# Rotating the second layer's queries and keys inside the projections that produce them

## What was changed

The rotation's phase for the second layer is gone. `latent_up` loads the tables behind the key and value weights, keeps six banks for the jobs and two for the swap products, and puts one swap product behind the jobs 12, 17, 22, 27 and 32 (counted from 0). VectorE multiplies by the sines ahead of the job that follows, and adds the cosines ahead of the job three later; GpSimd multiplies by the cosines. `krT` is the first tile turned, then the four of `qrT`.

```diff
-def latent_up(tr, cqT, ckvT, qnT, qrT, knT, v, wn, wr, q_loaded):
+def latent_up(tr, cqT, ckvT, qnT, qrT, knT, krT, v, wn, wr, q_loaded):
...
-    NB = 8
+    NB = 6
+    FIRST, APART = MH + MH // 2, 5
...
+    rotating = [krT[:, NCTX:T]] + [qrT[:, i, :] for i in range(MH // 2)]
...
+        rope, swap, part = ph.sb("rope", [P, 2, NLAT]), ph.sb("swap", [P, P]), ph.sb("part", [P, 2, NLAT])
+        swaps = [ph.ps(f"swaps{i}", [P, NLAT]) for i in range(2)]
...
+                sp.dma_start(swap[:], dr["c_swap"]).then_inc(rope_loaded, 16)
+                sp.dma_start(rope[:], dr["c_rope"]).then_inc(rope_loaded, 16)
+
+            @block.gpsimd
+            def _(pool):
+                pool.wait_ge(rope_loaded, 32)
+                for n, x in enumerate(rotating):
+                    pool.wait_ge(swapped, n + 1)
+                    nc.gpsimd.tensor_tensor(x, x, rope[:, 0, :], ALU.mult).then_inc(cosines, 1)
 
             @block.tensor
             def _(pe):
+                def swap_halves(n):
+                    if n == 0:
+                        pe.wait_ge(rope_loaded, 32)
+                    else:
+                        at = jobs.index(("qr", n - 1, 0))
+                        pe.wait_ge(read_dve if engines[at] == "dve" else read_act, drains.count(at + 1, engines[at]))
+                    if n >= 2:
+                        pe.wait_ge(sines, n - 1)
+                    nc.tensor.matmul(swaps[n % 2][:], swap[:], rotating[n], start=True, stop=True).then_inc(swapped, 1)
+
...
                     mm.then_inc(product, 1)
+                    if n >= FIRST and (n - FIRST) % APART == 0 and (n - FIRST) // APART < len(rotating):
+                        swap_halves((n - FIRST) // APART)
 
             @block.vector
             def _(dve):
+                def turn_halves(n):
+                    dve.wait_ge(rope_loaded, 32)
+                    dve.wait_ge(swapped, n + 1)
+                    nc.vector.tensor_tensor(part[:, n % 2, :], swaps[n % 2][:], rope[:, 1, :], ALU.mult).then_inc(sines, 1)
+
+                def add_cosines(n):
+                    x = rotating[n]
+                    dve.wait_ge(sines, n + 1)
+                    dve.wait_ge(cosines, n + 1)
+                    nc.vector.tensor_tensor(x, x, part[:, n % 2, :], ALU.add).then_inc(rotated, 1)
+
                 for n, job in enumerate(jobs):
+                    if n > FIRST and (n - FIRST) % APART == 1 and (n - FIRST) // APART < len(rotating):
+                        turn_halves((n - FIRST) // APART)
+                    if n > FIRST and (n - FIRST) % APART == 4 and (n - FIRST) // APART < len(rotating):
+                        add_cosines((n - FIRST) // APART)
...
-                    latent_up(tr, cqT, ckvT, qnT, qrT, knT, v, wn, wr, uq_loaded)
-                rotate(tr, [qrT[:, i, :] for i in range(MH // 2)] + [krT[:, NCTX:T]])
+                    latent_up(tr, cqT, ckvT, qnT, qrT, knT, krT, v, wn, wr, uq_loaded)
```

More of the change, by code:

```diff
@@ L2364, in latent_up @@
         bank = [ph.ps(f"bank{i}", [P, 512]) for i in range(NB)]
+        rope, swap, part = ph.sb("rope", [P, 2, NLAT]), ph.sb("swap", [P, P]), ph.sb("part", [P, 2, NLAT])
+        swaps = [ph.ps(f"swaps{i}", [P, NLAT]) for i in range(2)]
+        rope_loaded, swapped, sines = ph.sem("rope_loaded"), ph.sem("swapped"), ph.sem("sines")
+        cosines, rotated = ph.sem("cosines"), ph.sem("rotated")
         kv_loaded, product = ph.sem("kv_loaded"), ph.sem("product")
```

## The program it belongs to

```python
def apply_rope(x, ang):
    cos, sin = jnp.cos(a), jnp.sin(a)          # a: ang, broadcast over heads
    x1, x2 = xf[..., :half], xf[..., half:]
    return jnp.concatenate([x1 * cos - x2 * sin, x2 * cos + x1 * sin], axis=-1)

def mla_project(u, w_in, q_norm, kv_norm, w_uq, w_ukv):
    cq, ckv, k_rope = split_cols(u @ w_in, ODD_SPLITS)          # ranks 512, 256; 64 columns
    q = (rmsnorm(cq, q_norm) @ w_uq).reshape(b_, length, 8, 128 + 64)
    kv = (rmsnorm(ckv, kv_norm) @ w_ukv).reshape(b_, length, 8, 128 + 128)
    return q[..., :128], q[..., 128:], kv[..., :128], kv[..., 128:], k_rope

def odd_mixer(...):
    o_l = mla_latent(lqn, apply_rope(lqr, ang), lkn, apply_rope(lkr, ang), lv, ckn, ckr, cv)
```

## The kernel as it stood

| what | value |
|---|---|
| median of 3 runs | 2827.79 us (2823.54 to 2829.77) |
| profiled execution, its own time | 2822.94 us |
| its span in the trace | 2821.2 us |
| PE busy (TensorE) | 2472.2 us (88%) |
| DVE busy (VectorE) | 1188.8 us (42%) |
| ACT busy (ScalarE) | 422.9 us (15%) |
| POOL busy (GpSimd) | 856.4 us (30%) |

### Profiler output for the unedited kernel

The page is one execution under the profiler, slowest core; times in us unless marked ns, Lnnn a source line. Parts: engine busy times, 40 slices in busy tenths (PEclk is TensorE's granted clock), DMA queues, the critical chain, the costliest instruction groups (busy, mean ns, idle before and its releaser), DMA issues. The chain is left out here.

```text
span 2821.2 us, 30247 instructions
## 1 busy us (share of the span) xinstructions
PE 2472.2 (88%) x8861; PEld 1128.8 (40%) x8862; DVE 1188.8 (42%) x2415; ACT 422.9 (15%) x891; POOL 856.4 (30%) x1012
## 2 busy tenths in 40 slices
PE   6999794596599999999997897998399999999996
PEld 2565352442333333333333543554233333333332
DVE  2998255733632323333339312322543232323327
ACT  2000144211000000000003311332000000000002
POOL 0111102101245454545423001001154545454532
PEclk9999896798799999999998899999699999999997
DMA  7756000210599999999967300100579989989857
GB/s 252 231 188 235 19 1 1 66 67 33 208 360 365 365 349 350 364 364 353 366 254 289 97 30 9 60 22 31 202 291 344 342 329 335 339 335 333 336 202 276
DMA packets 163887, 634.29 MB, mean 225 GB/s; under 512 B 51711, under 2 KB 58283, under 8 KB 113507
## 3 DMA queue, kind: packets, MB, share of 16 engines
q10 hardware_dynamic: 59984, 389.57, 37.1%
q0 software_dynamic: 55280, 129.67, 12.6%
q1 hardware_dynamic: 48548, 114.13, 10.9%
HBM read 609.96 MB, written 74.58 MB: 243 GB/s over the span
## 5 line engine op out<-in xcount | busy, mean ns | idle before, releaser
L1759 POOL DMA_INDIRECT xg<-rows_x,p_idx x520 | 529.3, 1018 | 231.9 <-issue 120.9
L1847 PE MATMUL p_gu<-ring,p_xT 128*128 128x512 f32 x1024 | 454.2, 597 | 26.1 <-DVE p_xT L2088 26.1
L1859 PE MATMUL p_gu<-ring,p_xT 128*64 x1024 | 453.2, 595 | 0.0
L1860 PE MATMUL p_gu<-ring,p_xT 128*64 128x512 f32 x1024 | 453.2, 595 | 0.0
L2094 DVE TENSOR_TENSOR p_hid<-p_gu,p_sg 128x256 f32<-128x256 f32 x128 | 54.4, 425 | 579.0 <-ACT p_sg L1972 579.0
L1847 PEld LDWEIGHTS p_gu<-ring,p_xT 128*128 128x128 f32 x1024 | 191.7, 192 | 243.0 <-issue 243.0
L2088 DVE STREAM_TRANSPOSE p_xT<-xg 128x1024 f32<-128x1024 f32 x130 | 263.6, 2028 | 28.7 <-DMA xg<-rows_x,p_idx 26.9
L2104 DVE COPY p_ys<-p_y 128x512 f32<-128x512 f32 x128 | 88.5, 691 | 367.5 <-PE p_y L1888 189.5
L1859 PEld LDWEIGHTS p_gu<-ring,p_xT 128*64 128x64 f32 x1024 | 135.0, 137 | 263.8 <-issue 256.1
L1886 PE MATMUL p_y<-ring,p_hT 128*64 x512 | 235.1, 602 | 5.1 <-issue 5.1
L1875 PE MATMUL p_y<-ring,p_hT 128*128 128x512 f32 x512 | 236.9, 606 | 0.0
(11 more groups left out here) (445 smaller groups left out, 2975.9 us busy)
## 6 DMA issues: line engine op xcount, KB each, us to landing
ring<-in_w_exp_gate ACTq DMA_DIRECT2D x120, 1024.0 KB, 7.3
ring<-in_w_exp_up ACTq DMA_DIRECT2D x120, 1024.0 KB, 10.3
ring<-in_w_exp_down ACTq DMA_DIRECT2D x120, 1024.0 KB, 7.8
ring<-rows_y SPq DMA_DIRECT2D x80, 512.0 KB, 12.7
p_wm<-in_w_mod POOLq DMA_DIRECT2D x24, 1024.0 KB, 6.8
cat_e<-in_w_mod POOLq DMA_DIRECT2D x16, 1024.0 KB, 6.1
xg<-rows_x,p_idx POOLq DMA_INDIRECT x520, 5.3
p_wmod<-in_w_mod SPq DMA_DIRECT2D x4, 2048.0 KB, 15.7
```

Of the source, the lines that this page charges most:

```text
L1759: nc.gpsimd.indirect_dma_start(out=xg[q][:, part * D // QUADS:(part + 1) * D // QUADS], out_offset=None, in_=tr.rows_x[:, :].rearrange("t ...
L1847: mm = nc.tensor.matmul(gu[q][:], xT[q][:, k, :], w[:, :, k, :], start=(k == 0), stop=(k == KD - 1))
L1859: nc.tensor.matmul(gu[q][lower, :], xT[q][:, k, lower], wa[:, :, k, :], start=first, stop=last)
L1860: mm = nc.tensor.matmul(gu[q][upper, :], xT[q][:, k, upper], wb[:, :, k, :], start=first, stop=last)
```

## A guess before measuring

The prediction took TensorE to bound the up projections and a latency chain, engines mostly idle, to bound the rotation behind them. Its terms: -16.3 + 4.3 - 2.4 = -14.4 us, to 2813.4 us, range 2806.5 to 2819.5.

## Measured

The kernel needs nearly the same time, 0.37% less.

The changed kernel takes 2816.89 us (median of 20 runs, 2808.27 to 2823.73), the kernel before 2826.71 us (median of 20 runs, 2818.42 to 2837.84). The ratio is 0.9963, with a 95% interval from 0.9952 to 0.9974: about 10.5 us less, between 7.3 and 13.6 us (the two medians themselves lie 9.8 us apart).

A forecast was written before the change was run, and what follows sets the result against it.

The forecast's parts named there:

- The forecast of this part: Rotation behind the up projections: its 16.3 us leave the path, five swap products add 4.3 us.
- The step: Up projections on TensorE: five swap products of two passes, 0.43 us per pass, add 5 x 0.86 = 4.3 us.
- The rival: Up projections: VectorE's in-order waits for GpSimd hold copies and TensorE, 5 x 4 = 20 us more, 2833 us; slower 0.03.
- the two banks fewer: Up projections: six banks instead of eight still leave several microseconds before a late copy holds TensorE.
- The step that failed: Attention's first scores: with under 2 us idle ahead, no clock drop; 5.11 us becomes about 2.7, some 2.4 us gained.
- one wait of 2.25 us: Wait at 1755.95 us in the kernel before; it left a pass at 0.70 us, so no clock drop was expected.
- Nothing behind it has a fixed start: Everything after the changed stretch: the summed gain of 14.4 us should reach the kernel's end whole.

## Looking back

### Why the prediction was right, and where a step of it was not

The prediction was 2813.4 us with a range from 2806.5 to 2819.5, as a gain of 14.4 us; measured were 2816.89 us and, by the ratio of the timed runs, a gain of 10.5 us (7.3 to 13.6). Direction and range held; the size was forecast somewhat too large.

- **Main cause of the gain.** The rotation was a bare chain with a load in front of it: 16.3 us from the last copy of the projections to the last sum, all on the path. Run inside the projections it costs only its five swap products on TensorE. From the keys' first pass to the first scores the kernel took 59.21 us before and 47.24 us after, 11.97 us less. The forecast of this part was -16.3 + 4.3 = -12.0 us.
- **What the rotation still costs.** The step put five products at 0.86 us on TensorE's path, 4.3 us in all. With the rotation left out of the changed kernel the stretch took 42.94 us, 4.30 us less than with it. The step held.
- **Nothing is held by the waits.** The rival, VectorE waiting for GpSimd and so TensorE for banks, was priced at 20 us. TensorE was busy for 45.66 of 45.66 us through the keys and values, and the 4.30 us leave no room for it. It did not occur. Nor did the two banks fewer hold it: without the rotation the passes on keys and values took 20.80 and 20.76 us with six banks, the same as with eight before.
- **Where the gain comes from.** With the same rotation placed behind the last job, in the same phase and with early tables, the stretch was 53.23 us. So 6.0 us come from the tables being there, one boundary less and a chain 0.7 us shorter (11.05 us, 11.73 before), and 6.0 us more from the overlap.
- **The step that failed: the clock at the attention's start.** The prediction expected -2.4 us, as the shorter pause would spare the first scores the half clock; one wait of 2.25 us that had done no harm was its ground, and it put down nothing for the second scores. The first scores did go from 5.11 to 2.82 us. But the second scores, which had run at full clock before (2.85 us), fell to the half clock and took 4.41 us, so that first to third scores went from 15.88 to 15.16 us: 0.7 us, not 2.4. With TensorE kept busy through the 2.26 us pause between first and second scores these took 2.85 us and the stretch 13.60 us. In the kernel before, a pause of the same length stood behind scores that had just run at half clock; in the kernel after it stood behind some 86 us of unbroken full-clock work (1652.6 to 1738.5 us), a pause of 1.55 us and the first scores. One harmless wait was too little to go by in any case: behind some 98 us of unbroken full-clock work in the experts, a single pause of 2.45 us was followed by the half clock in the trace of the kernel without the rotation, and one of 2.60 us was not in the trace of the kernel after.
- **The sum.** With the clock's part as measured it is -12.0 - 0.7 = -12.7 us, inside the interval of the timed runs; -14.4 us is outside it. "Nothing behind it has a fixed start" held: from the third scores to the end the two traces took 1058.2 and 1057.5 us.

What stays open: the filled pause was traced once, so that the 2.26 us pause brought the clock down is likely and not certain. Whether it would do so without the 1.55 us pause that precedes it by 4.3 us was not tried, and the single pauses in the experts went both ways, so what decides when the clock falls is not shown.

### What to carry to other kernels

Here a short phase whose engines wait for each other was worth the length of its chain; put inside a neighbour that one engine bounds, it cost only that engine's share of it, which the pace of passes had given before anything was built. Have its tables loaded early: about half of the gain came from that, the boundary saved and a slightly shorter chain. When a long pause of TensorE is removed, do not book the clock as regained before looking at the next pauses: here the half clock moved to the next one, and it is the sum over the following few steps that counts. That one pause of a given length did no harm does not show that the next will not.

### What the runs showed of the hardware

The half clock moved. With a pause of 6.36 us before the attention its first scores took 5.11 us and its second 2.85; with 1.55 us the first took 2.82 and the second, behind a further pause of 2.26 us, 4.41 us (4.48 us in the kernel without the rotation). With 3.32 us, behind swap products that had partly run at half clock already, it was the first again, 4.51 us, then 2.85. The length of a pause alone did not decide it: behind some 98 us of unbroken work at full clock in the experts, the half clock followed a pause of 2.45 us in one trace and did not follow one of 2.60 us in another.

VectorE and GpSimd slowed each other in the bare chain and not in the spread one. With the rotation behind the last job, a sum on VectorE took 1.66 us while GpSimd multiplied the next tile, and 0.69 us where GpSimd stood still; two cosine products on GpSimd took 2.94 us together. Where a sum began 0.03 us ahead of a cosine product (1734.26 and 1734.29 us), the sum took 0.69 us and the product 1.79 us, so it was not always the sum that paid. Spread over the jobs, every sum on `qrT` took 0.68 us and every cosine product 1.27 us; none of the sums met a cosine product. The sines, which read one operand from PSUM, took 0.68 to 0.69 us in both, beside a cosine product or not. The Trainium skill, GPSIMD Engine Reference, section 1 (Specifications), says that GpSimd's access to SBUF is shared with VectorE and that VectorE instructions with two SBUF inputs contend for it. The trace agrees: the sums have two such inputs and stretched from 0.69 to 1.66 us, the sines have one and did not.
